# One transformer layer with 64 routed experts: routing for both token blocks in turns, tokens split into memory of their own, and the shared down product behind the first routed turn

## What was changed

What moves, in the order of the diff. SyncE reads each expert's number just ahead of that expert's two gate and up transfers, and the gate and up load of pair 2 goes ahead of the down load of pair 1, which alone now waits for the shared down product (`M.used_d`). `xg`, the gathered tokens, takes the memory of `xt_hi` and `xt_lo`, and the split tokens take memory that `xg` had. The split tokens no longer share memory with `xt_hi`.

```diff
+def load_order():
+
+    loads = []
+    for _, places, load, _, _ in TURNS[1:]:
+        pairs = range(load, load + len(places) // 2)
+        loads += [("gate_up", p, None) for p in pairs]
+        loads += [("down", p, j) for p in pairs for j in range(2)]
+    second = loads.index(("gate_up", 2, None))
+    loads.insert(1, loads.pop(second))
+    return loads
+
+
+LOADS = load_order()
+
...
-        xg, = lay(arena_at, arena_at + 16 * 1024, F32, ("xg", [P, 2, DC, 4 * ROWS]))
+        xg, = lay(at_end - 20 * 1024, at_end - 4 * 1024, F32, ("xg", [P, 2, DC, 4 * ROWS]))
+        tok = lay(arena_at, arena_at + 16 * 1024, F32R, ("tok_hi", [P, TB, DC, P]), ("tok_lo", [P, TB, DC, P]))
...
-                for g, n in enumerate(("w_gate_e", "w_up_e")):
-                    for j in range(2):
+                for j in range(2):
+                    expert = pair(j)
+                    for g, n in enumerate(("w_gate_e", "w_up_e")):
                         at_ = (2 * g + j) * UNIT
-                        sp.dma_start(ring[:, load % 2, at_:at_ + UNIT], one_row(n, pair[j], DC))\
+                        sp.dma_start(ring[:, load % 2, at_:at_ + UNIT], one_row(n, expert, DC))\
                             .then_inc(landed_gu[load % 2], 16)
 
-            def load_pair_down(load, pair):
+            def load_down_of(load, j, expert):
 
                 if load >= 2:
                     sp.wait_ge(y_ps, 4 * (TURN_OF[load - 2] + 1))
-                for j in range(2):
-                    at_ = (4 + j) * UNIT
-                    sp.dma_start(ring[:, load % 2, at_:at_ + UNIT], one_row("w_down_e", pair[j], 2))\
-                        .then_inc(landed_dn[load % 2], 16)
+                at_ = (4 + j) * UNIT
+                sp.dma_start(ring[:, load % 2, at_:at_ + UNIT], one_row("w_down_e", expert, 2)).then_inc(landed_dn[load % 2], 16)
 
...
             sp.wait_ge(M.used_g, 2 * G_SH + 2)
-            sp.wait_ge(M.used_d, D_SH + 2)
             sp.wait_ge(ordered, 1)
-            for _, places, load, _, _ in TURNS[1:]:
-                ids = [sp.value_load(order_i[0:1, i:i + 1], min_val=0, max_val=E - 1) for i in places]
-                for k in range(len(places) // 2):
-                    load_gate_up(load + k, ids[2 * k:2 * k + 2])
-                for k in range(len(places) // 2):
-                    load_pair_down(load + k, ids[2 * k:2 * k + 2])
+            ids = {}
+
+            def ordered_expert(load, j):
+
+                turn = TURN_OF[load]
+                i = TURNS[turn][1][2 * (load - TURNS[turn][2]) + j]
+                ids[load, j] = sp.value_load(order_i[0:1, i:i + 1], min_val=0, max_val=E - 1)
+                return ids[load, j]
+
+            for what, load, j in LOADS:
+                if what == "gate_up":
+                    load_gate_up(load, lambda j: ordered_expert(load, j))
+                else:
+                    if load == 1:
+                        sp.wait_ge(M.used_d, D_SH + 2)
+                    load_down_of(load, j, ids[load, j])
```

```diff
-                act.wait_ge(S.used_d, at(d + 1, it, by))
+                if S is not M or d != D_SH:
+                    act.wait_ge(S.used_d, at(d + 1, it, by))
...
-                hi_gated(D_SH)
                 act.wait_ge(rt_pos, 2)
-                act.activation(by_expert[:, :], bank(5)[:, 0:2 * P], ACT.Copy).then_inc(rt_sc, 1)
-                act.wait_ge(M.used_g, 2 * G_SH + 2)
-                for b in range(TB):
-                    act.activation(tok[0][:, b, :, :], h_chunks[:, b, :, :], ACT.Copy).then_inc(tok_hi, 1)
+                act.activation(by_expert[:, :], bank(6)[:, 0:2 * P], ACT.Copy).then_inc(rt_sc, 1)
...
+                act.wait_ge(M.used_g, 2 * G_SH + 2)
+                for b in range(TB):
+                    act.activation(silu[:, b, :], bank(4 + b)[:, 0:FF], ACT.Silu).then_inc(M.silu_done, 1)
                 gathered(0)
                 gathered(2)
+                hi_gated(D_SH)
                 for s in range(N_TURN):
+                    if s == 0:
+                        act.wait_ge(M.gated, 2)
                     body(s)
...
+            hi_down(D_SH)
             act.wait_ge(rt_ps, 1)
             act.activation(score_t, bank(7)[0:E, 0:T], ACT.Sigmoid).then_inc(rt_sc, 1)
-            hi_down(D_SH)
-            act.wait_ge(M.used_g, 2 * G_SH + 2)
             for b in range(TB):
-                act.activation(silu[:, b, :], bank(4 + b)[:, 0:FF], ACT.Silu).then_inc(M.silu_done, 1)
+                act.wait_ge(h_ready, 4 + b + 1)
+                act.activation(tok[0][:, b, :, :], h_chunks[:, b, :, :], ACT.Copy).then_inc(tok_hi, 1)
...
                 gathered(1)
+                pick_rows(1)
                 gathered(3)
-                row_weight(0)
-                pick_rows(1)
+                lo_gated(D_SH)
                 rows_beyond()
                 rows_of_big()
+                row_weight(0)
                 for s in range(N_TURN):
...
             split_lo(G_SH, 0, True)
             split_lo(G_SH, 1, True)
+            lo_down(D_SH)
 
...
+            def both(step):
+
+                for b in range(TB):
+                    ins = step(b)
+                link(ins)
...
+            def choice(b):
+                return dve.tensor_tensor(tmp(b, 0), scores(b), rbias, ALU.add)
...
+            for step in (choice, tops, group_sums, group_max, group_taken, group_in, group_penalty, masked_choice, expert_max,
+                         expert_taken, expert_in, taken_scores, score_sum, score_inverse):
+                both(step)
+            weights(0)
+            weights(1).then_inc(rt_sel, 1)
+
+            def tok_rest(b, half):
+
+                dve.wait_ge(tok_hi, b + 1)
+                cs = slice(4 * half, 4 * half + 4)
+                return dve.tensor_tensor(tok[1][:, b, cs, :], h_chunks[:, b, cs, :], tok[0][:, b, cs, :].bitcast(F32),
+                                         ALU.subtract)
+
+            tok_rest(0, 0)
             dve.wait_ge(rt_pos, 1)
             dve.scalar_tensor_tensor(out=od[:, 2:3], in0=bank(7)[:, 192:193], scalar=QROWS + 0.5, in1=od[:, 4:5],
                                      op0=ALU.is_lt, op1=ALU.max)
...
-            lo_gated(D_SH)
+            tok_rest(0, 1)
             dve.wait_ge(rt_pos, 2)
...
-            tok_rest(0)
+            tok_rest(1, 0)
             dve.wait_ge(rt_pos, 3)
...
             pick_rows(0)
-            tok_rest(1).then_inc(tok_lo, 1)
+            tok_rest(1, 1).then_inc(tok_lo, 1)
+            gate(M, 0, 0)
             sparse_phase()
```

```diff
+            pe.wait_ge(M.lo_g, 2 * G_SH + 1)
+            shared_rows(0, 0, 0, 4)
+            shared_rows(1, 0, 0, 4).then_inc(M.used_g, 1)
+            pe.wait_ge(M.lo_g, 2 * G_SH + 2)
+            shared_rows(0, 1, 0, 2)
+            counts()
+            shared_rows(0, 1, 2, 2)
+            running()
+            shared_rows(1, 1, 0, 4).then_inc(M.used_g, 1)
+            in_places()
```

```diff
                     rows_gate_up(s)
+                    if s == 0:
+                        pe.wait_ge(M.at_lo, D_SH + 1)
+                        pick_t(0)
+                        for b in range(TB):
+                            down(M, D_SH, b)
...
                 for n in range(4):
+                    if n == 2:
+                        pe.wait_ge(M.gated, 2)
                     fill(n)
-                pe.wait_ge(xg_first, 4)
-                pick_t(0)
+                pe.wait_ge(xg_rest, 1)
+                turn(M, 0)
                 for s in range(N_TURN):
                     body(s)
```

More of the change, by code:

```diff
@@ L423, in build @@
         HALF = {k: (0 if k == 2 else 2 if k == 4 else 4 if k == 9 else 6) for k in (2, 4, 9, 11)}
-        tok = [t[:, :, :].rearrange("p c t -> p (c t)").rearrange("p (b c n) -> p b c n", b=TB, c=DC)
-               for t in (xt_hi, xt_lo)]
         def fill_bank(n):
@@ new lines, in expert_in, with taken_scores, score_sum, score_inverse @@
+            def expert_in(b):
+                return dve.tensor_scalar(sel01(b), tmp(b, 2), -2e38, None, ALU.is_lt)
+            def taken_scores(b):
+                return dve.tensor_tensor(tmp(b, 2), sel01(b), scores(b), ALU.mult)
+            def score_sum(b):
+                return dve.reduce_sum(small_tmp(b, 5, 8, 1), tmp(b, 2), AX)
+            def score_inverse(b):
+                return dve.reciprocal(small_tmp(b, 5, 9, 1), small_tmp(b, 5, 8, 1))
+            def weights(b):
+                return dve.tensor_scalar(weight(b), tmp(b, 2), small_tmp(b, 5, 9, 1), 2.5, ALU.mult, ALU.mult)
@@ L2504, in _ @@
             last.then_inc(rt_ps, 1)
-            gate_up(M, G_SH, 0, 0)
-            gate_up(M, G_SH, 0, 1)
-            pe.wait_ge(rt_sel, 1)
             before = con[:, C_MASK:C_MASK + P]
-            pe.matmul(bank(7)[:, 0:E], before, rt[:, 8 * E:9 * E], start=True, stop=True)
-            pe.matmul(bank(7)[:, E:2 * E], before, rt[:, 9 * E:10 * E], start=True, stop=False)
```

(32 more changed lines are left out.)

106 lines of the change are left out of this document (51 added, 55 removed).

## What the kernel has to compute

```python
scores = sigmoid(xt @ w_router)                 # 256 tokens x 64 experts
choice = scores + router_bias
# 8 groups of 8 experts: the 4 groups with the best sum of their 2 best, then the 8 best experts of those
emask  = four_best_groups(choice)
_, eidx = top_k(where(emask, choice, NEG), 8)
wts = scores[eidx] / sum(scores[eidx]) * 2.5
# each expert, on the tokens that chose it:
ye = (silu(x @ w_gate_e[e]) * (x @ w_up_e[e])) @ w_down_e[e] * wts
# and for all tokens the shared expert
y  = sum(ye) + (silu(x @ w_gate_sh) * (x @ w_up_sh)) @ w_down_sh
```

## Baseline

| | before |
|---|---|
| median of 3 runs (lowest to highest) | 1350.07 us (1348.17 to 1350.25) |
| the profiled execution | 1351.17 us |
| its span on the core | 1349.4 us |
| mean granted clock of TensorE | 0.954 of full speed |
| PE busy | 1214.6 us (90%) |
| DVE busy | 554.2 us (41%) |
| ACT busy | 452.0 us (33%) |
| HBM read | 355.89 MB |

### One profiled run, no edit

The page is one execution under the profiler, slowest core; times in us unless marked ns, Lnnn a source line. Parts: engine busy times, 40 slices in busy tenths (PEclk is TensorE's granted clock), DMA queues, the critical chain, the costliest instruction groups (busy, mean ns, idle before and its releaser), DMA issues.

```text
span 1349.4 us, 16311 instructions
## 1 busy us (share of the span) xinstructions
PE 1214.6 (90%) x6501; PEld 841.4 (62%) x6504; DVE 554.2 (41%) x805; ACT 452.0 (33%) x657; POOL 45.6 (3%) x66
## 2 busy tenths in 40 slices
PE   3799999879799789969999869999989988899998
PEld 0677677765344335424554328888879866688886
DVE  0545545674111112211121146464456654544444
ACT  1345445242111112201222134444445544444443
POOL 1000000000000000000000020020010001000000
PEclk9799999979899889979999979999999978899999
DMA  9986565548999999999999996555525106355540
GB/s 345 374 292 241 217 222 185 209 165 331 376 422 420 393 422 421 421 387 422 421 421 421 417 331 196 187 187 187 198 100 187 63 1 210 122 199 189 187 152 32
DMA packets 115087, 360.03 MB, mean 267 GB/s; under 512 B 14995, under 2 KB 62404, under 8 KB 83980
## 3 DMA queue, kind: packets, MB, share of 16 engines
q1 hardware_dynamic: 113360, 352.71, 69.1%
q10 hardware_dynamic: 1340, 2.94, 0.6%
q0 software_dynamic: 320, 3.46, 0.6%
HBM read 355.89 MB, written 4.50 MB: 267 GB/s over the span
## 4 chain that ended last, share of the span: by engine, by line
PE 80%; DMA 9%; DVE 5%; ACT 3%; issue 1%; POOL 1%; SPq 1%; ACTq 0%; DVEq 0%; POOLq 0%
PE bank L1943 30%; PE bank L2120 16%; PE bank L2047 9%; DMA ring<-in_w_up_e 6%; PE bank L2145 5%; PE bank L1994 5%; PE bank L2097 3%; PE bank L2157 3%; DMA att<-in_buckets 1%; PE bank L2212 1%; DMA raw_g<-in_w_in 1%; PE bank L1959 1%; PE bank L2234 1%; DVE g_lo L1243 1%; PE bank L2036 1%
## 5 line engine op out<-in xcount | busy, mean ns | idle before, releaser
L1243 DVE TENSOR_TENSOR g_lo<-raw_g,g_hi 128x2048 fp32r<-128x2048 f32 (+2 forms) x88 | 201.8, 2295 | 119.1 <-ACT g_hi L798 62.4
L2120 PE MATMUL bank<-ring,xg 128*64 128x512 f32 (+1 forms) x1152 | 211.9, 636 | 41.6 <-DMA ring<-in_w_up_e 41.6
L1943 PE MATMUL bank<-g_hi,xt_hi 128*128 128x512 f32 (+1 forms) x592 | 240.1, 406 | 5.8 <-DVE xt_lo L1859 2.2
L1943 PE MATMUL bank<-g_hi,xt_lo 128*128 128x512 f32 (+1 forms) x592 | 232.7, 393 | 0.0
L1943 PE MATMUL bank<-g_lo,xt_hi 128*128 128x512 f32 (+1 forms) x592 | 232.4, 392 | 0.0
L2120 PEld LDWEIGHTS bank<-ring,xg 128*64 128x64 f32 (+1 forms) x1152 | 65.6, 133 | 184.5 <-issue 184.5
L1943 PEld LDWEIGHTS bank<-g_hi,xt_hi 128*128 128x128 f32 x592 | 113.0, 191 | 35.7 <-issue 10.2
L1943 PEld LDWEIGHTS bank<-g_hi,xt_lo 128*128 128x128 f32 x592 | 112.6, 190 | 24.1
L1943 PEld LDWEIGHTS bank<-g_lo,xt_hi 128*128 128x128 f32 x592 | 112.9, 191 | 21.2
L2145 PE MATMUL bank<-ring,a_t 128*64 128x512 f32 (+1 forms) x576 | 102.2, 597 | 1.4 <-DVE pickT L1346 0.9
L1388 DVE SCALAR_TENSOR_TENSOR arena<-arena,w_row_of,bank 128x256 f32<-128x256 f32 x28 | 13.5, 481 | 218.4 <-ACT arena L918 214.3
(11 more groups left out here) (347 smaller groups left out, 1579.9 us busy)
## 6 DMA issues: line engine op xcount, KB each, us to landing
ring<-in_w_gate_e SPq DMA_DIRECT2D x64, 1024.0 KB, 12.5
ring<-in_w_up_e SPq DMA_DIRECT2D x64, 1024.0 KB, 16.5
ring<-in_w_down_e SPq DMA_DIRECT2D x64, 1024.0 KB, 15.5
raw_g<-in_ffn_w_gu SPq DMA_DIRECT2D x44, 1024.0 KB, 8.5
raw_g<-in_w_in SPq DMA_DIRECT2D x26, 1024.0 KB, 7.0
raw_d<-in_ffn_w_down SPq DMA_DIRECT2D x22, 1024.0 KB, 4.9
ada_d<-in_w_ada SPq DMA_DIRECT2D x16, 1024.0 KB, 5.0
raw_g<-in_w_out SPq DMA_DIRECT2D x8, 1024.0 KB, 5.1
```

Source lines behind the costliest of these rows:

```text
L1243: dve.tensor_tensor(lo, raw, hi.bitcast(F32), ALU.subtract).then_inc(S.lo_g, 1)
L1943: last = pe.matmul(out_, src[s][:, c, b * P:(b + 1) * P], w((g_hi, g_lo)[m], i), start=start and i == 0 and k == 0, stop=stop and i == len ...
L2120: last = pe.matmul(bank(4)[r, :].rearrange("p (g n) -> p g n", g=2), xg[:, s // 2 % 2, c, at_:at_ + r.stop - r.start], gate_up_raw(pair, j ...
```

## Measured

New time over old: 1.0032, so close to no change.

The changed kernel takes 1354.68 us (median of 20 executions, 1352.44 to 1360.27), the kernel before 1350.34 us on the same chip: ratio 1.0032, 95% interval 1.0022 to 1.0042. It is 0.3% slower, some 4.3 us. The forecast was 1353.0, in a range of 1348.0 to 1356.5.

What follows compares the result with a forecast made beforehand. The weight stream bounds the routed stage except where waits hold it up, first at turn 1's product end. +5.9 - 5.5 + 2.6 = +3.0 us takes the profiled 1351.17 to 1354.2, the median to 1353.0; range 1348 to 1356.5.

Steps and rivals of the forecast that it cites:

- The front: From the shared gate and up product to turn 0: turn 0 begins at 310.4 instead of 315.97, gain 5.5 us.
- The back: To turn 1's product end: the shared down product and `pick_t(0)` now lie on the path, loss 5.9 us.
- one sign of being wrong: At turn 1: the prediction is wrong if the gate and up product ends before 334.5 or after 339 us.
- The other sign: At the quads: the prediction is wrong if a quad's product starts as soon after the one before as it did.
- Unchanged at 11 to 12 us: Behind each quad: last issue to landing stays 11 to 12 us, while the first issue comes 0.6 us later.
- The early start: Stream of weights begins 6.9 us sooner, but pair 3 still waits for turn 1's product, so all is lost.
- The reads: Expert numbers read behind the wait: 0.6 us at turn 1 and quads 2, 8, 15, plus 0.2; 2.6 us.
- Rival 1: Reads are hidden, or TensorE ends turn 1 sooner by as much: 1350.1 us, no change; chance 0.17.
- Rival 2: Stream's early start is carried, turn 1's product ending by 331 us: 1345.8 at most, or 1347.5; chance 0.08.
- Rival 3: TensorE's clock falls in the token split wait; four fills cost up to 4.1 us more: 1356 with 3; chance 0.10.

Runs made afterwards that it cites:

- late_start: Changed kernel, with SyncE made to wait for the last of the four fills before the first ordered load; ratio 1.0025 to the kernel before.
- before_reads_behind: Kernel before, with each expert's number read behind the wait, just ahead of that expert's gate and up transfers; 1354.64 us, ratio 1.0027.
- reads_ahead: Changed kernel, with both expert numbers of a load read ahead of the wait for the product two loads back; 1349.66 us, ratio 0.9985.
- no_shared_down: Changed kernel without the 24 matmuls of the shared down product behind turn 0's product; 1352.2 us, ratio 1.0014 to the kernel before.

## Looking back

### Why the prediction was right, and where it was not

**The front.** Forecast: turn 0's product 5.5 us earlier. From the router matmul to turn 0 it is 33.72 before and 28.03 in `late_start`: 5.7. In the execution profiled after, 4.95 by the shared product's start, for the 1.3 of the clock. VectorE's routing of both blocks took 6.2 us where 6.5 were forecast.

**The back.** Forecast 5.9, measured 6.0 (turn 0's product to the end of turn 1's: 20.57 before, 26.57 in `late_start`). Turn 1's product ends 0.3 us later against the router matmul, forecast 0.4.

**The signs that were named.** By the times of the profiled execution one sign of being wrong was met: turn 1's product ends at 339.57, and "after 339" was to mean wrong. Of these 2.7 us beyond the forecast 336.9, 2.0 were there already when the shared product began (290.28, not 288.30), and 1.3 are the clock's fall in the fills; the rest is 0.6 us earlier than forecast. The other sign held only in part: quad 2's product starts 13.3 us behind turn 1's end, 13.1 before. The first transfer goes out 0.6 us later, but the last one lands 10.41 us after its issue, not 11.39, so at turn 1 just 0.2 us reach the product. "Unchanged at 11 to 12 us" was wrong there. (In the row of GB/s the slice from 742 to 776 us, 417, is a fourth exception beside the three named; nothing rests on it.)

**The early start.** Forecast: lost whole. `late_start` shows it, within the 2 us of its median.

**The reads.** This is the term that was mis-sized: forecast 4 x 0.6 + 0.2 = 2.6, measured 3.7 by the medians of `before_reads_behind` and its kernel before, 6.3 between the ratios of the changed kernel and `reads_ahead` (some 2.5 uncertain), and by B 453.1 to 454.6 with the reads behind (455.4 in `no_shared_down`) against 449.5 to 449.9 ahead, some 4. The 0.6 us of one read was right, and the 2.6 for all of them nearly: the ways between the products grew by 1.7 to 2.5 us. Wrong was to price nothing but these ways. The forecast took the duration of a quad's product as fixed, when it hangs on how much of it is at 1.2 GHz: 1.2 to 1.6 us more at quad 8, 0.3 to 0.6 at quad 15, and up to 0.4 less at quad 27. This term of 1.2 to 2.2 us is missing from the sum.

The prediction worked out a sum of 3.4 from the floor of about 600 ns for a tensor_load that the Trainium skill gives (page "DMA: Bandwidth & Descriptors", section "Latency and other measured facts"). That sum is nearer to what was measured, but by chance: the instruction takes 0.28 us here (L637, L638), and a whole read 0.58.

**The rivals.** Rival 1 fell by both reads experiments. Rival 2 fell by `late_start`. Its own condition, turn 1's product over 2.6 us earlier, was met only in `no_shared_down` (5.2 us). There the stream did become the bound, and B gave back 1.8 us. Rival 3 named the right mechanism at the wrong place: the wait for the token split seldom brings the clock down, and filling it gains nothing; the clock that costs time is that of the quads. It does so before the change too.

**Sum.** 0.3 + 3.9 = 4.2 us by the traces, 4.3 by the medians, 3.0 forecast. That the front and the back cancel was forecast for the right reason. That the sum came within 1.3 us although the products' term was missing is in part luck: the term is of the size of the reads themselves.

### What to carry to other kernels

Keep instructions that a wait doesn't need ahead of it, above all on a queue that feeds a stream which runs dry at that wait: 0.6 us at a few places became some 4. Where TensorE waits for a transfer, price the product behind it at both clocks, and reckon with a delay of tenths that moves it by more than a microsecond, as at quad 8; where such a product releases the next transfer, a few products of zeros in the wait are worth trying, sized to end before the transfer lands. And when an edit moves two stretches by nearly equal amounts, measure the distances between fixed points of the program, not the two spans.

### What had not been expected of the hardware

The time of a routed product at 1.2 GHz does not grow in proportion to how late it starts but in a jump: in nine of ten profiles 2.7 to 2.9 us of half clock in quad 8 when it begins 3.9 to 4.2 us after the clock's fall, 5.3 to 5.9 us when it begins 4.4 to 5.0 us after it. Products of zeros held the clock up like real ones: 5.8 us of them ahead of quad 8 gave 1.3 to 2.9 us back there. With zeros ahead of all four quads the kernel before became 0.33% faster, `reads_ahead` 0.26%, and the changed kernel 0.68%. And the spread of executions of one kernel, 8 us here, goes with TensorE's clock: the mean granted clock and the time have a correlation of -0.95 and a slope of -0.8 us for 0.001.
